# Delta-rule inverses of a two-block network on one core: fewer, larger transfers of the 16x16 block inverses, and gate row sums from a spread stationary column

## What was changed

In `store_diagonal` the 16 stores go in two groups, first the 8 of one direction, which wait for m, then the 8 of the other, which wait for its transpose. Inverse and transpose of a block now lie side by side, so `load_inverse` stores them with one transfer instead of four and brings them in with 8 transfers instead of 16, each twice as large. The zeroing of their home in `block_inverse` is one memset and stands ahead of the wait for the blocks. The row sums come from 8 products a head whose stationary operand is one column of the gate repeated over 128 columns, in place of ScalarE's scaled masks and two products with ones; ScalarE's `gates` falls away. The reads of xb and xt by the other engines only change their addresses, of which one is shown.

```diff
...
         NU = 8
-        rg, dec, mb, xb, xt, atl = (cut(T2 + 1024 * k, NU, P) for k in range(6))
+        last_u, dec, mb = (cut(T2 + 1024 * k, NU, P) for k in range(3))
+        atl = cut(T2 + 5120, NU, P)
         state = cut(T2 + 6144, 2, P)
...
         PREFETCH_SLOT = window_at["mg2", GATES2_DN] % SLOTS
-        in_ring = [ring[:, (PREFETCH_SLOT + 1 + k // 3) % SLOTS, 1024 * (k % 3):1024 * (k % 3 + 1)].rearrange("p (u n) -> p u n", n=P) for k in range(9)]
+        in_ring = [ring[:, (PREFETCH_SLOT + 1 + k // 3) % SLOTS, 1024 * (k % 3):1024 * (k % 3 + 1)].rearrange("p (u n) -> p u n", n=P) for k in range(7)]
         atts = [cut(R2 + 512 * k, 4, P) for k in range(4)]
...
         pbuf, kbe, vb = in_ring[3:6]
-        xbs, xts = (xb, in_ring[7]), (xt, in_ring[8])
+        inverses_at = [cut(T2 + 3072, 2 * NU, P), ring[:, (PREFETCH_SLOT + 3) % SLOTS, 1024:3072].rearrange("p (u n) -> p u n", n=P)]
+        xks = [v.rearrange("p (u k) n -> p u k n", k=2) for v in inverses_at]
...
         BLOCK, NBLK = 16, P // 16
+        both_blocks = consts[0:NBLK * NU, 2 * P + 256:2 * P + 768]
         m_blocks, x_blocks, xt_blocks, x_outer = (consts[0:NBLK * NU, 2 * P + 256 * k:2 * P + 256 * (k + 1)] for k in range(4))
...
-        st_dp = stage("dn_prepare", BC, st_mla, pe="rows gram mt", act="rg relu_t relu dec dec_t mt",
+        st_dp = stage("dn_prepare", BC, st_mla, pe="rows gram mt", act="relu_t relu dec dec_t mt",
                       dve="tmask0 tmask1 smask0 smask1 att0 att1 gb0 gb1 m")
...
         st_dv = stage("dn_sides", BC, pool="vb ke")
-        st_di = stage("dn_blocks", BC, pool="zb zt zero eye " + " ".join(f"t{k} s{k}" for k in range(BLOCK - 1)) + " turned")
+        st_di = stage("dn_blocks", BC, pool="z zero eye " + " ".join(f"t{k} s{k}" for k in range(BLOCK - 1)) + " turned")
         st_dl = stage("dn_levels", BC, st_lk,
...
+        def x_half(h, d):
+            return xks[h % 2][:, 4 * d:4 * d + 4, d, :]
+
+        def xt_half(h, d):
+            return xks[h % 2][:, 4 * d:4 * d + 4, 1 - d, :]
+
+        def x_unit(h, u):
+            return xks[h % 2][:, u, u // 4, :]
+
+        def xt_unit(h, u):
+            return xks[h % 2][:, u, 1 - u // 4, :]
+
         class DnDve:
...
                 self.p, self.l, self.s = (Do(dve, st, "dve", h) for st in (st_dp, st_dl, st_ds))
-                self.att, self.mb, self.xt = atts[h % 4], mbs[h % 3], xts[h % 2]
+                self.att, self.mb = atts[h % 4], mbs[h % 3]
                 self.beta = lambda d: bT.rearrange("p (t n) -> p t n", n=16)[:, :, h + d * 8:h + d * 8 + 1].to_broadcast([P, 4, P])
...
-            def gates(self):
-                do = self.p
-                if self.h:
-                    do.wait("pe", "rows", self.h - 1)
-                do("rg", self.scaled(rg, lambda d, t: dcon(("le", "ge")[d]), lambda d, t: gT[:, 16 * t + 8 * d + self.h:16 * t + 8 * d + self.h + 1]))
-
             def scaled(self, out, source, factor):
...
                 this.l.end()
-                if h + 3 < BC:
-                    heads[h + 3].gates()
             before.out()
...
                 do = self.p
-                do.wait("act", "rg")
                 if self.h == 1:
...
                     st_dl_wait(self.pe, "act", "w", self.h - 3)
-                for d in range(2):
-                    last = nc.tensor.matmul(bank(2 + d), ones, wide(rg, d), start=True, stop=True)
+                for d, m in enumerate(("le", "ge")):
+                    for t in range(4):
+                        n = 16 * t + 8 * d + self.h
+                        last = nc.tensor.matmul(bank(2 + d, t * P, P), gT[:, n:n + 1].to_broadcast([P, P]), dcon(m), start=True, stop=True)
                 do("rows", last)
...
                 for u in range(4 * d, 4 * d + 4):
-                    last = nc.tensor.matmul(two(0)[:, u, :], atl[:, u, :], self.xt[:, u, :], start=True, stop=True)
+                    last = nc.tensor.matmul(two(0)[:, u, :], atl[:, u, :], xt_unit(self.h, u), start=True, stop=True)
                 do(f"p{l}{d}", last)
...
             this.out()
-        M_STORES, X_LOADS = 16 * 2 * NBLK, 16 * 2 * NBLK
+        M_STORES, X_LOADS = 16 * 2 * NBLK, 16 * NBLK
         m3, x3, xt3 = (v.rearrange("p (i j) -> p i j", j=BLOCK) for v in (m_blocks, x_blocks, xt_blocks))
         def block_inverse(pool, h):
             do = Do(pool, st_di, "pool", h)
-            pool.wait_ge(blocks_landed, 16 * (h + 1))
             if h >= 2:
                 st_dl_wait(pool, "pe", "w", h - 2)
-            do("zb", nc.gpsimd.memset(xbs[h % 2], 0.0))
-            do("zt", nc.gpsimd.memset(xts[h % 2], 0.0))
+            elif h == 0:
+                barrier(pool, "mla")
+            do("z", nc.gpsimd.memset(inverses_at[h % 2], 0.0))
+            pool.wait_ge(blocks_landed, 16 * (h + 1))
             if h:
-                pool.wait_ge(blocks_stored, 64 * h)
+                pool.wait_ge(blocks_stored, 16 * h)
             do("zero", nc.gpsimd.memset(x_blocks, 0.0))
             do.own()
             do("eye", nc.gpsimd.memset(x_blocks[:, 0:256:BLOCK + 1], 1.0))
...
                     block_inverse(pool, h + 1)
         def store_diagonal(sp, h):
-            S["dn_prepare"].upto(sp, "act", "mt", h)
             if h:
                 sp.wait_ge(blocks_landed, 16 * h)
-            for b in range(NBLK):
-                rows = slice(BLOCK * b, BLOCK * (b + 1))
-                for d, m in enumerate((half_units(mbs[h % 3], 0), lower_t)):
-                    sp.dma_start(a["dn_m"][d, b].rearrange("t i j -> i t j"), m[rows, :, rows]).then_inc(diag_stored, 16)
+            for d, m in enumerate((half_units(mbs[h % 3], 0), lower_t)):
+                if d:
+                    S["dn_prepare"].upto(sp, "act", "mt", h)
+                else:
+                    S["dn_prepare"].upto(sp, "dve", "m", h)
+                for b in range(NBLK):
+                    rows = slice(BLOCK * b, BLOCK * (b + 1))
+                    sp.dma_start(a["dn_m"][b, d].rearrange("t i j -> i t j"), m[rows, :, rows]).then_inc(diag_stored, 16)
             sp.wait_ge(diag_stored, M_STORES * (h + 1))
             if h:
                 S["dn_blocks"].upto(sp, "pool", "turned", h - 1)
-            sp.dma_start(m_blocks, a["dn_m"].rearrange("d b t i j -> (d b t) (i j)")).then_inc(blocks_landed, 16)
+            sp.dma_start(m_blocks, a["dn_m"].rearrange("b d t i j -> (b d t) (i j)")).then_inc(blocks_landed, 16)
         def load_inverse(sp, h):
             S["dn_blocks"].upto(sp, "pool", "turned", h)
             if h:
                 sp.wait_ge(diag_landed, X_LOADS * h)
-            for d in range(2):
-                rows = slice(4 * NBLK * d, 4 * NBLK * (d + 1))
-                for k, v in enumerate((x_blocks, xt_blocks)):
-                    sp.dma_start(a["dn_x"][(d + k) % 2, :, d].rearrange("b t i j -> b t (i j)"), v[rows, :]).then_inc(blocks_stored, 16)
-            sp.wait_ge(blocks_stored, 64 * (h + 1))
+            sp.dma_start(a["dn_x"], both_blocks).then_inc(blocks_stored, 16)
+            sp.wait_ge(blocks_stored, 16 * (h + 1))
             for b in range(NBLK):
                 rows = slice(BLOCK * b, BLOCK * (b + 1))
-                for k, v in enumerate((xbs[h % 2], xts[h % 2])):
-                    sp.dma_start(v[rows, :, rows], a["dn_x"][k, b].rearrange("d t i j -> i (d t) j")).then_inc(diag_landed, 16)
+                sp.dma_start(inverses_at[h % 2][rows, :, rows], a["dn_x"][NU * b:NU * (b + 1)].rearrange("u (k i j) -> i (u k) j", k=2, j=BLOCK)).then_inc(diag_landed, 16)
         oflat = cut(L_AT + L_Q * T, BC * T)
         ov = lv[:, L_Q:L_Q + BC, :]
...
     args["experts"] = nc.dram_tensor("experts_dram", (4, P, KEYS, 64), F32, kind="Internal").ap()
-    args["dn_m"] = nc.dram_tensor("dn_m_dram", (2, 8, 4, 16, 16), F32, kind="Internal").ap()
-    args["dn_x"] = nc.dram_tensor("dn_x_dram", (2, 8, 2, 4, 16, 16), F32, kind="Internal").ap()
+    args["dn_m"] = nc.dram_tensor("dn_m_dram", (8, 2, 4, 16, 16), F32, kind="Internal").ap()
+    args["dn_x"] = nc.dram_tensor("dn_x_dram", (64, 512), F32, kind="Internal").ap()
     build(nc, args)
...
     out = r.results[0]["out_dram"]
...
```

More of the change, by code:

```diff
@@ L643, in scan_homes @@
         def scan_homes(h):
-            return (rg, dec, mb) if h == BC - 1 else in_ring[:3]
+            return (last_u, dec, mb) if h == BC - 1 else in_ring[:3]
         CHUNKS = 4
@@ L2424, in conv_act @@
             heads = latent["dn", "act"] = [DnAct(act, h) for h in range(BC)]
-            first, second = heads[:2]
+            first = heads[0]
             now = latent["l2_q"]
-            first.gates()
             for it in range(4):
@@ L2438, in conv_act @@
                     first.transposed()
-                    second.gates()
         def conv_pe(pe):
@@ L2617, in inverse @@
                 self.l.wait("pe", f"x{l}{d}")
-                self.l(f"x{l}{d}", nc.vector.tensor_tensor(half_units(self.xt, d), half_units(self.xt, d), tiles(d), ALU.add))
```

(13 more changed lines are left out.)

## The computation

```python
def gated_delta_chunked(q, k, v, g, beta, s0):
    ...
    gc = jnp.cumsum(g, axis=-1)
    ...
    decay = jnp.exp(jnp.where(incl, gc[..., :, None] - gc[..., None, :], -jnp.inf))
    kb = k * beta[..., None]
    m = jnp.where(strict, jnp.einsum('bhnid,bhnjd->bhnij', kb, k) * decay, 0.0)
    rhs = jnp.concatenate([v * beta[..., None], kb * jnp.exp(gc)[..., None]], axis=-1)
    sol = lax.linalg.triangular_solve(m + jnp.eye(CHUNK, dtype=m.dtype), rhs,
                                      left_side=True, lower=True, unit_diagonal=True)
    u, w = sol[..., :dv], sol[..., dv:]
    ...
```

## Baseline

| | us |
|---|---|
| median of 3 executions | 4113.94 |
| lowest and highest | 4110.23, 4114.64 |
| the profiled execution | 4112.44 |
| its span in the profile | 4110.7 |
| TensorE matmul busy in the span | 3933.9 (96%) |
| VectorE, ScalarE, GpSimd busy | 2777.6, 1899.4, 147.2 |

### One profiled run, no edit

The page is one execution under the profiler, slowest core; times in us unless marked ns, Lnnn a source line. Parts: engine busy times, 40 slices in busy tenths (PEclk is TensorE's granted clock), DMA queues, the critical chain, the costliest instruction groups (busy, mean ns, idle before and its releaser), DMA issues. The chain is left out here.

```text
span 4110.7 us, 61940 instructions
## 1 busy us (share of the span) xinstructions
PE 3933.9 (96%) x25598; PEld 3558.5 (87%) x25598; DVE 2777.6 (68%) x4377; ACT 1899.4 (46%) x2941; POOL 147.2 (4%) x316
## 2 busy tenths in 40 slices
PE   8999989999999999987879999999999999999998
PEld 8999977999998889776778999888888888888887
DVE  8888663668767777454446654998676666666666
ACT  4444473443454234364534444155555555555554
POOL 0000000000000000014420000000000000000000
PEclk9999999999999999998889999999999999999999
DMA  8888634358855544220013644538545545545542
GB/s 313 322 322 320 217 124 152 113 193 286 311 185 211 193 166 144 103 86 10 13 46 131 210 164 140 188 155 317 220 174 215 213 182 205 216 189 194 225 190 103
DMA packets 166456, 766.85 MB, mean 187 GB/s; under 512 B 41376, under 2 KB 59424, under 8 KB 96928
## 3 DMA queue, kind: packets, MB, share of 16 engines
q1 hardware_dynamic: 166176, 762.90, 50.1%
HBM read 738.19 MB, written 24.64 MB: 186 GB/s over the span
## 5 line engine op out<-in xcount | busy, mean ns | idle before, releaser
L3651 PE MATMUL ps<-pieces,gact_parts 128*128 128x512 f32 x3072 | 701.8, 389 | 0.2 <-DVE gact_parts L3766 0.2
L3651 PEld LDWEIGHTS ps<-pieces,gact_parts 128*128 128x128 f32 x3072 | 574.7, 188 | 119.9 <-DVE gact_parts L3766 0.6
L3624 PE MATMUL ps<-hp_parts,pieces 128*128 128x512 f32 x1664 | 588.9, 399 | 0.0
L897 PE MATMUL ps<-x_rounded,ring_rounded 128*128 128x256 f32 x1952 | 545.6, 280 | 0.0
L3745 DVE TENSOR_TENSOR pieces<-ring,pieces 128x512 fp32r<-128x512 f32 x464 | 320.9, 692 | 263.1 <-ACT pieces L3693 262.0
L3626 PE MATMUL ps<-hp_parts,pieces 128*128 128x256 f32 x1664 | 467.3, 281 | 0.0
L3693 ACT ACTIVATE pieces<-ring 128x512 fp32r<-128x512 f32 x464 | 293.4, 632 | 351.8 <-PE ps L3626 243.4
L3693 ACT ACTIVATE pieces<-area 128x512 fp32r<-128x512 f32 x460 | 289.8, 630 | 273.2 <-PE ps L3651 190.5
L3745 DVE TENSOR_TENSOR pieces<-area,pieces 128x512 fp32r<-128x512 f32 x460 | 317.2, 690 | 134.5 <-ACT pieces L3693 126.1
L3624 PEld LDWEIGHTS ps<-hp_parts,pieces 128*128 128x128 f32 x1664 | 312.7, 188 | 77.7
L897 PEld LDWEIGHTS ps<-x_rounded,ring_rounded 128*128 128x128 f32 x1952 | 369.1, 189 | 0.0
(11 more groups left out here) (579 smaller groups left out, 8931.2 us busy)
## 6 DMA issues: line engine op xcount, KB each, us to landing
ring<-u_dram SPq DMA_DIRECT2D x128, 1024.0 KB, 6.6
area<-v_dram SPq DMA_DIRECT2D x115, 1024.0 KB, 8.9
ring<-w_mod_dram SPq DMA_DIRECT2D x96, 1024.0 KB, 7.2
ring<-w_mg_dram SPq DMA_DIRECT2D x80, 1024.0 KB, 4.8
ring<-w_z_dram SPq DMA_DIRECT2D x77, 1024.0 KB, 5.4
ring<-w_branch_dram SPq DMA_DIRECT2D x80, 512.0 KB, 4.0
ring<-w_out_dram SPq DMA_DIRECT2D x32, 1024.0 KB, 4.9
ring<-w_y_dram SPq DMA_DIRECT2D x20, 1024.0 KB, 4.8
```

Source lines behind the costliest of these rows:

```text
L897: return nc.tensor.matmul(out, rest, hn_rounded[:, k, :], start=False, stop=last)
L3624: both = nc.tensor.matmul(bank(s).rearrange("p (a t) -> p a t", t=T), piece[:, b, 0, k * P:(k + 1) * P], hp2[:, :, c, :], start=(j == 0 an ...
L3651: last = nc.tensor.matmul(out, gact[:, 1 - k, ga, s, t * P:(t + 1) * P], piece[:, b, va, :], start=(s == 0 and w == 0), stop=(s == GROUP - ...
```

## Forecast, written ahead of the run

The prediction took a serial chain through SyncE and GpSimd to bound each head. Waits 40 us, first products 8 us and row sums 1 us sum to 49 us less: 4065 us, between 4052 and 4084.

## Timing with the edit

Change in run time: -1.3%.

The new kernel takes 4057.51 us (median, 4054.84 to 4061.38), the kernel before 4113.18 us in the same series: a ratio of 0.9866, 95% interval 0.9849 to 0.9883, so 55.7 us less. The span of the profiled execution went from 4110.7 to 4055.2 us.

What follows compares the result with a forecast made beforehand.

Steps and rivals of the forecast that it cites:

- serial chain through SyncE and GpSimd: At the heads: this chain, not TensorE, bounds each head before the change, at 37.7 us from one head's loads to the next's.
- The pieces of a turn: In the heads' chain: fewer load issues save 3.8 us, one store about 2, early memsets 0.96 each; 7.7 us a turn.
- The waits: TensorE at the first products of all eight heads: 40 of 42.9 us of waiting go; the last head may still wait.
- TensorE as the new limit: At the heads: TensorE's own work, some 34 us a head, becomes the limit above a chain turn of about 30 us.
- The clock: Sixteen first products a head, 3.76 us after a long wait, 2.02 after a short one: about 8 us return in all.
- The row sums: Row sums of the heads on TensorE: they stream the same columns and were given 1 us.
- The rival of the forecast: Transfers with twice the pieces land late, or repeated-column weight loads cost much: turn grows 1.5 us, about 4126 us; slower 0.02.

## Afterwards

### Why the prediction was right

The forecast was 4065 us, 49 us less, with a range of 4052 to 4084; it took 4057.51 us, 55.7 us less.

The main cause is as forecast: before, every head waited for a serial chain through SyncE and GpSimd (16x16 inverses stored to DRAM and loaded back, the next head's diagonal blocks stored and loaded, their inversion on GpSimd), and the change shortened a turn of it from 37.8 to 31.5 us. With the transfers and the memset alone, without the new row sums, the kernel took 4063.75 us, 50.2 of the 55.7 us; with the row sums alone it took 4113.03 us, the same as before.

- **The pieces of a turn.** The forecast took 7.7 us out: 3.8 for eight fewer load issues, 2 for one store instead of four, 1.8 for the memset. By the rows of the new trace these are 3.85, 1.7 and 1.8 us, some 7.3 in all (the 2 us that one store was to take, an estimate from no row, were 2.25). The turn fell by 6.3 us, to 31.5 and not to the 30 us of the forecast: single issues on SyncE now and then take about a microsecond more (eight loads took 4.75 us in one turn and 3.75 in most), and once the diagonal stores landed 1.8 us later than in the other turns. Put back one at a time, sixteen loads cost 22.5 us and the memset 11.5 us by the medians (6.4 us by the traces, from the first product of head 0 to that of head 7). Four stores cost only 5.4 us, as far as such a difference can be read: most of the 1.7 us was not their number. Written straight into the new array four of them took 1.72 us to issue, and 2.70 us into the old one.
- **The waits.** 40 of TensorE's 42.9 us of waits at the first products were to go; 36.5 went, 6.4 are left. That is 3.5 us less than forecast, while 10 us more of busy time went than forecast (the clock, below). That the sum came out near is in part these two errors offsetting each other.
- **TensorE as the new limit.** This step was half wrong. TensorE's own work was put at some 34 us a head, above the chain's 30 us. The chain would then have had 4 us of room, and eight more load issues a turn (3.2 us when they were put back) would have cost next to nothing; they cost 22.5 us. In the new trace the chain's turn is 31.5 us, and the first products of heads 3 to 6 stand 31.5, 33.3 and 34.8 us apart. TensorE waits 1.56 us for the chain at the last head, but in that head's turn of the chain GpSimd had waited for TensorE. So the two are nearly level, and which of them sets the end of the new kernel is not shown.
- **The clock.** This is the term that was mis-sized: 8 us were expected, worked out from the first products alone (3.76 us for sixteen after a wait of 11.35 us, 2.02 us after a short one). In the whole stage TensorE's busy time fell by 18.5 us, from 229.5 to 210.9, at a mean granted clock of 0.97 instead of 0.88: the slow level lasted beyond the first products. The granted clock was 0.50 over the sixteen products after the long wait and 1.00 over those after the short one. The Trainium skill ("TensorE: Matmul & The Clock Gate", What's actually happening) says that an idle TensorE is granted 1.2 GHz and a busy one 2.4 GHz; the trace agrees, the sixteen products after the long idle time took 1.86 times as long. The slow level is not gone: from 2024 to 2036 us of the new trace the granted clock was 0.72. But the 18.5 us are no gain of their own. With the waits of the kernel before filled by spare products the clock rose to 0.96 and the time did not move (4114.12 us). The faster clock let TensorE follow the shorter chain.
- **The row sums.** 1 us was given to them. They are worth nothing on the kernel before; on top of the transfers the two medians differ by 6.2 us, with intervals that overlap. The products themselves are not shorter; what goes is a wait of TensorE for ScalarE's masks. It was 0.9 us in one head before the change and 11.3 us in four heads with the new transfers and the old masks; there TensorE, and not the chain, set a pace of 33.87 us for heads 3 to 6.

The parts agree roughly: 22.5 us for the loads, 11.5 for the memset, 5.4 for the number of stores and 6.2 for the row sums are about 46 us, with intervals of some 7 us to either side; the 1.1 us of the store's old layout, in seven turns, would be another 7.7 us, as an estimate, which makes about 53 of 55.7 us. The rival of the forecast, that larger transfers land so late that each turn grows, fell: the 16 KB loads landed in a median of 1.9 us, the 8 KB ones in 1.7 us. The two store groups and their earlier first wait were not tried alone; in both traces the diagonal stores of heads 2 to 7 start within 0.2 us of the last load's issue, so they waited for neither m nor its transpose.

### What to carry to other kernels

Where small transfers hang on each other, count the issues on the one queue that makes them: here each cost SyncE about 0.45 us, whether it moved 4, 8 or 16 KB, and half of sixteen loads was worth 22.5 us. The Trainium skill ("DMA: Bandwidth & Descriptors", Rules for kernel authors) advises to join many small transfers and puts those below 64 KB down as mostly overhead; these runs agree, with 8 and 16 KB. Find the chain that no engine's busy share shows by following one head's store to the next head's, and price a change by what it takes out of that turn: work saved on engines beside it, and a faster clock there, moved nothing until the chain was shorter. Then look at once for what lies just behind it, as ScalarE's masks did here.

### What was not expected of the hardware

- The time of an issue on SyncE did not follow the number of pieces: 8 KB loads took a median of 431 ns and 16 KB loads, with twice the pieces, 448 ns; 128 KB in one store took 461 ns. It differed between forms of the pattern: the four old 32 KB stores took a median of 636 ns each, four that wrote plain rows of a two-dimensional array 415 ns.
- The issue of a single load can take up to 1.45 us in the new kernel, where the median of its kind is 448 ns. The eight loads of one turn took 1 us longer for it; what held them up is open.
- A stationary operand that repeats one column over 128 cost no more to load than another: a median of 190 ns for the weight load of the new row sums, 188 ns on average for the weight loads of the large products of the page. Sixteen products of 128 columns took 1.95 us where four of 512 had taken 1.88 us at the full clock.
